# Two-block transformer on one core: expert weights and modulation sums as single-pass products, and a last group done by token halves

**Profile.** How to read it: one execution, slowest core, us unless ns; L and a number is a source line. 1 busy time by engine, 2 the same in 40 slices (tenths; PEclk the granted TensorE clock), 3 DMA queues, 4 the chain that set the end, 5 groups by cost and what they waited for, 6 DMA issues and landing times.

```text
span 3485.8 us, 41837 instructions
## 1 busy us (share of the span) xinstructions
PE 3426.2 (98%) x15760; PEld 2822.5 (81%) x15760; DVE 2248.6 (65%) x2053; ACT 1394.9 (40%) x1077; POOL 482.1 (14%) x293
## 2 busy tenths in 40 slices
PE   8999999999999999999998999999999999999998
PEld 7888888877887888778887888888888888888886
DVE  6664546787887887754575493445666655555556
ACT  6343434343333333443554344443333333333333
POOL 0000005200000000100000187663000000000000
PEclk9999999999999999999999999999999999999999
DMA  7555556788888888744454456767566565555552
GB/s 264 193 190 181 190 190 253 296 309 307 316 309 295 305 313 305 249 149 165 157 204 167 167 212 219 237 236 269 220 229 228 196 225 205 198 199 204 200 198 108
DMA packets 148934, 789.17 MB, mean 226 GB/s; under 512 B 14316, under 2 KB 47356, under 8 KB 61656
## 3 DMA queue, kind: packets, MB, share of 16 engines
q1 hardware_dynamic: 85680, 610.47, 48.1%
q0 software_dynamic: 25840, 145.80, 11.4%
q10 hardware_dynamic: 37312, 31.46, 2.8%
HBM read 751.96 MB, written 35.71 MB: 226 GB/s over the span
## 4 chain that ended last, share of the span: by engine, by line
PE 89%; DVE 4%; issue 2%; ACT 2%; DMA 1%; DVEq 0%; ACTq 0%; SPq 0%; POOLq 0%
PE ps L1757 28%; PE ps L1759 27%; PE ps L1758 27%; PE ps L1785 2%; PE ps L2252 2%; ACT hi L531 1%; DVE adaacc L1265 1%; DMA adaraw<-in_w_ada 1%; PE ps L1951 1%; DVE lo L999 1%; DVE y L1680 0%; PE ps L1887 0%; PE ps L1864 0%; PE ps L2073 0%; PE ps L1875 0%
## 5 line engine op out<-in xcount | busy, mean ns | idle before, releaser
L531 ACT CAST hi<-raw 128x2048 fp32r<-128x2048 f32 x576 | 1099.7, 1910 | 1857.0 <-PE ps L1759 1842.4
L999 DVE TENSOR_TENSOR lo<-raw,hi 128x2048 fp32r<-128x2048 f32 x500 | 1145.0, 2291 | 870.8 <-ACT hi L531 857.3
L1757 PE MATMUL ps<-hi,hTh 128*128 128x512 f32 x3040 | 1203.0, 396 | 0.7 <-DVE hTl L1007 0.7
L1759 PE MATMUL ps<-hi,hTl 128*128 128x512 f32 x3040 | 1186.2, 390 | 0.0
L1758 PE MATMUL ps<-lo,hTh 128*128 128x512 f32 x3040 | 1185.3, 390 | 0.0
L1757 PEld LDWEIGHTS ps<-hi,hTh 128*128 128x128 f32 x3040 | 572.5, 188 | 125.5 <-issue 9.5
L1759 PEld LDWEIGHTS ps<-hi,hTl 128*128 128x128 f32 x3040 | 571.8, 188 | 120.4
L1758 PEld LDWEIGHTS ps<-lo,hTh 128*128 128x128 f32 x3040 | 572.8, 188 | 114.3
L1757 PE MATMUL ps<-hi,pactTh 128*128 128x512 f32 x992 | 389.6, 393 | 2.8 <-DVE y L1680 2.6
L390 POOL TENSOR_TENSOR lo<-raw,hi 128x2048 fp32r<-128x2048 f32 x76 | 360.1, 4744 | 224.8 <-ACT hi L531 224.8
L1759 PE MATMUL ps<-hi,pactTl 128*128 128x512 f32 x992 | 386.5, 390 | 0.0
(11 more groups left out here) (349 smaller groups left out, 2288.1 us busy)
## 6 DMA issues: line engine op xcount, KB each, us to landing
raw<-in_w_peer SPq DMA_DIRECT2D x256, 1024.0 KB, 4.8
raw<-in_w_ffn SPq DMA_DIRECT2D x132, 1024.0 KB, 6.6
adaraw<-in_w_ada POOLq DMA_DIRECT2D x96, 1024.0 KB, 7.1
raw<-in_w_first SPq DMA_DIRECT2D x88, 1024.0 KB, 4.8
raw<-in_w_second SPq DMA_DIRECT2D x72, 1024.0 KB, 4.8
raw<-in_w_merge SPq DMA_DIRECT2D x28, 1024.0 KB, 5.0
w_scratch<-wst ACTq DMA_DIRECT2D x32, 512.0 KB, 3.3
wc<-w_scratch POOLq DMA_DIRECT2D x32, 512.0 KB, 4.7
```

What stands on the lines that cost most here:

```text
L531: nc.scalar.copy(hi[:, s, :], raw[:, s, :]).then_inc(hi_done, 1)
L999: V.tensor_tensor(lo[:, s, :], raw[:, s, :], hi[:, s, :].bitcast(F32), ALU.subtract).then_inc(lo_done, 1)
L1757: T.matmul(out, th[stat], hi[:, s, cut], start=start, stop=False)
L1759: return T.matmul(out, tl[stat], hi[:, s, cut], start=False, stop=stop)
```

**Starting point.**

| | before |
|---|---|
| median of three runs | 3481.17 us |
| the profiled execution: its own time, its span | 3487.38 us, 3485.8 us |
| granted PE clock, mean (1 is 2.4 GHz) | 0.993 |
| busy share of PE, DVE, ACT, POOL | 98%, 65%, 40%, 14% |
| chain that ended last: PE, DVE, ACT | 89%, 4%, 2% |
| stretch 700 to 1470 us (modulation beside the FFN): PE, DVE busy; DMA share | 765.33 us, 623.66 us; 0.82 |
| stretch 2160 to 2390 us (groups with expert weights): PE, DVE, POOL busy; DMA share | 230.00 us, 110.68 us, 148.17 us; 0.71 |
| stretch 3474 to 3486 us (the end): PE, DVE, ACT busy; DMA share | 0.00 us, 6.67 us, 1.54 us; 0.47 |

**Reference program.**

```python
mod = silu(c) @ w_ada + b_ada                 # (1, 12288): shifts, scales and gates, 6 x 2048
sh1, sc1, ga1, sh2, sc2, ga2 = jnp.split(mod, 6, axis=-1)
...
w = jax.nn.softmax(vs, axis=-1)               # vs, e: 128 chosen experts of a token, their scores and numbers
...
act = gelu(jnp.einsum('thkd,td->thk', u[e], h)) * w
y = jnp.einsum('thk,thkd->td', act, vt[e])
...
x = x + ga2 * y
out = x * rsqrt(mean(x * x, axis=-1) + 1e-6) * g_final
```

**Change tried.** Three parts. (1) One step now makes the weights of 4 tokens: the weights are split into a leading part and a rest, the second one-hot is multiplied by both, and one matmul of 256 columns in float32r gives both halves; ACT copies the leading half out, DVE adds the rest, ACT stores one step later. There are 64 steps instead of 32, so `EARLY` goes from 17 to 25 (24 early down-groups, 7 groups in turn). ACT's exponential of the choice stands two pieces earlier. (2) A modulation split is rounded by ACT, its rest taken by DVE, and summed by four float32r matmuls instead of two of float32. (3) At the end, DVE first multiplies all of y by `ga2` and adds it to x (eight instructions), then takes the last group's chunks from PSUM, scaled, straight into x; each chunk is multiplied by `g_final` when its squares are done, the last chunk is done by token halves, and ACT scales and SP stores by halves too.

```diff
-W_GROUPS = SEQ // 32
+W_GROUPS = SEQ // 16
...
-    oh = at("oh", [P, 2, 2, 8, P], F32, A + 24 * K)
-    wst = at("wst", [P, 2, 8, P], F32, A + 16 * K)
+    oh1 = at("oh1", [P, 2, 4, P], F32R, A + 24 * K)
+    oh2 = at("oh2", [P, 2, 4, 2, P], F32R, A + 28 * K)
+    whi = at("whi", [P, SEQ], F32R, A + 50 * K)
+    wst = at("wst", [P, 2, 4, P], F32, A + 16 * K)
...
+    weight_parts = ps[:, 4:6, :].rearrange("p b (t e n) -> p (b t) e n", t=2, e=2)
...
-            for c in range(4):
-                sp.wait_ge(sem("final"), 2 * c + 2)
-                cut = slice(512 * c, 512 * c + 512)
-                sp.dma_start(t["out"].rearrange("(k p) d -> p k d", p=P)[:, :, cut], x[:, :, cut])\
+            def store(k, cut):
+                sp.dma_start(t["out"].rearrange("(k p) d -> p k d", p=P)[:, k, cut], x[:, k, cut])\
                     .then_inc(sem("out_st"), 16)
+
+            sp.wait_ge(sem("final"), 1)
+            store(0, slice(1536, D))
+            sp.wait_ge(sem("final"), 2)
+            store(0, slice(0, 1536))
+            sp.wait_ge(sem("final"), 3)
+            store(1, slice(1536, D))
+            sp.wait_ge(sem("final_act"), 1)
+            store(1, slice(0, 1536))
...
+            def ada_hi(a, u):
+                act.wait_ge(sem("ada_sum"), 16 * a + 16)
+                if not isinstance(a, int) or a >= 1:
+                    act.wait_ge(sem("ada_mm"), a)
+                nc.scalar.copy(adah[:], adaacc[:, u]).then_inc(sem("ada_hi"), 1)
...
+                    if j == 8:
+                        ada_hi(b + 2, u)
...
+            early_group(EARLY_TOP - 2, 0, choice_exp)
+            early_group(EARLY_TOP - 1, 1, lambda s: None)
+
+            def weights_out(n, v):
+
+                act.wait_ge(sem("weights_mm"), n + 1)
+                if not isinstance(n, int) or n >= 2:
+                    act.wait_ge(sem(f"w_st{v}"), 8 * (n - v))
+                nc.scalar.copy(wst[:, v], weight_parts[:, :, 0]).then_inc(sem("weights_out"), 1)
+
+            def store_weights(n, v):
+
+                act.wait_ge(sem("w_sum"), n + 1)
+                rows = slice(4 * n, 4 * n + 4) if isinstance(n, int) else bass.ds(4 * n, 4)
                 act.dma_start(w_d[rows].rearrange("t (a b) -> a t b", b=N_KEYS), wst[:, v]).then_inc(sem(f"w_st{v}"), 16)
 
+            def weights_by(n, v):
+                weights_out(n, v)
+                if not isinstance(n, int) or n >= 1:
+                    store_weights(n - 1, 1 - v)
+
             for u in range(2):
-                early_group(EARLY_TOP + u, u, lambda s: weights_out(2 * u + s // 2, s % 2, u == 0 and s < 2))
+                early_group(EARLY_TOP + u, u, lambda s: weights_by(4 * u + s, s % 2))
             with act.Fori(EARLY_TOP // 2 + 1, (EARLY - 1) // 2) as m:
                 for u in range(2):
-                    early_group(2 * m + u, u,
-                                lambda s: weights_out(4 * m + (2 * u + s // 2 - 2 * EARLY_TOP), s % 2, False))
+                    early_group(2 * m + u, u, lambda s: weights_by(8 * m + (4 * u + s - 4 * EARLY_TOP), s % 2))
...
+                if s == 0:
+                    store_weights(SEQ // 4 - 1, 1)
...
+            def last_squares(k):
+                act.wait_ge(sem("x_ready"), 4 + k)
+                act.wait_ge(sem("sq_done"), 8 * 5 + 5 + k)
+                nc.scalar.activation(gst[:, k], x[:, k, 1536:D], ACT.Square, accum_out=sq[:, k, 3:4])\
+                    .then_inc(sem("sq_done"), 1)
+
+            def tile_root(k):
+                act.wait_ge(sem("ms_done"), 6 + k)
+                nc.scalar.activation(rstd[:, 0, k:k + 1], ssum[:, k:k + 1], ACT.Sqrt).then_inc(sem("root_done"), 1)
+
+            last_squares(0)
+            tile_root(0)
+            last_squares(1)
+            tile_root(1)
+            act.wait_ge(sem("rstd_done"), 7)
+            nc.scalar.activation(x[:, 1, 0:1536], x[:, 1, 0:1536], ACT.Copy, scale=rstd[:, 1, 1:2])\
+                .then_inc(sem("final_act"), 1)
...
+            def ada_lo(a, u):
+                dve.wait_ge(sem("ada_hi"), a + 1)
+                V.tensor_tensor(adal[:, u], adaacc[:, u], adah[:].bitcast(F32), ALU.subtract).then_inc(sem("ada_lo"), 1)
...
-            def one_hots(i, v, first):
-                if not first:
-                    dve.wait_ge(sem("weights_mm"), 2 * i + (v - 1))
-                tok = slice(16 * i + 8 * v, 16 * i + 8 * v + 8) if isinstance(i, int) else bass.ds(16 * i + 8 * v, 8)
-                row = iota[:].rearrange("p (o b) -> p o b", o=1).to_broadcast([P, 8, P])
-                for e in range(2):
-                    key = picksT[:, e, tok].rearrange("p (t o) -> p t o", o=1).to_broadcast([P, 8, P])
-                    ins = V.tensor_tensor(oh[:, v, e], row, key, ALU.is_equal)
-                ins.then_inc(sem("one_hots_raw"), 1)
-                dve.wait_ge(sem("one_hots_raw"), 2 * i + (v + 1))
-                weight = picksT[:, 2, tok].rearrange("p (t o) -> p t o", o=1).to_broadcast([P, 8, P])
-                V.tensor_tensor(oh[:, v, 1], oh[:, v, 1], weight, ALU.mult).then_inc(sem("one_hots"), 1)
-
-            one_hots(0, 0, True)
-            one_hots(0, 1, True)
-            with dve.Fori(1, SEQ // 16) as i:
+            rests = ps[:, 7, SEQ:2 * SEQ]
+            step(V.tensor_copy(whi[:], picksT[:, 2]))
+            step(V.tensor_tensor(rests, picksT[:, 2], whi[:].bitcast(F32), ALU.subtract))
+            step(V.tensor_copy(picksT[:, 2], whi[:].bitcast(F32)))
+
+            def one_hots(n, v):
+                if not isinstance(n, int) or n >= 2:
+                    dve.wait_ge(sem("weights_mm"), n - 1)
+                tok = slice(4 * n, 4 * n + 4) if isinstance(n, int) else bass.ds(4 * n, 4)
+                row = iota[:].rearrange("p (o b) -> p o b", o=1).to_broadcast([P, 4, P])
+                first, second, weight = (picksT[:, e, tok].rearrange("p (t o) -> p t o", o=1).to_broadcast([P, 4, P])
+                                         for e in range(3))
+                rest = rests[:, tok].rearrange("p (t o) -> p t o", o=1).to_broadcast([P, 4, P])
+                V.tensor_tensor(oh2[:, v, :, 0], row, second, ALU.is_equal)
+                V.tensor_tensor(oh1[:, v], row, first, ALU.is_equal).then_inc(sem("one_hots_raw"), 1)
+                dve.wait_ge(sem("one_hots_raw"), n + 1)
+                chosen = oh2[:, v, :, 0].bitcast(F32)
+                V.tensor_tensor(oh2[:, v, :, 1], chosen, rest, ALU.mult).then_inc(sem("one_hots_lo"), 1)
+                dve.wait_ge(sem("one_hots_lo"), n + 1)
+                V.tensor_tensor(oh2[:, v, :, 0], chosen, weight, ALU.mult).then_inc(sem("one_hots"), 1)
+
+            def weights_sum(n, v):
+                dve.wait_ge(sem("weights_out"), n + 1)
+                V.tensor_tensor(wst[:, v], wst[:, v], weight_parts[:, :, 1], ALU.add).then_inc(sem("w_sum"), 1)
+
+            one_hots(0, 0)
+            one_hots(1, 1)
+            weights_sum(0, 0)
+            with dve.Fori(1, SEQ // 8) as i:
                 for v in range(2):
-                    one_hots(i, v, False)
+                    one_hots(2 * i + v, v)
+                    weights_sum(2 * i + (v - 1), 1 - v)
+            weights_sum(SEQ // 4 - 1, 1)
...
-            for j in range(4):
-                peer_down(PEER_GROUPS - 1, j, 4 * QUADS - 3 + j)
-                if j == 0:
-                    dve.wait_ge(sem("tail_in"), 48)
-                dve.wait_ge(sem("y_sum"), 4 * PEER_GROUPS - 1 + j)
-                cut = slice(512 * j, 512 * j + 512)
-                step(V.tensor_tensor(y[:, :, cut], y[:, :, cut], ga2[:, cut].rearrange("p (o n) -> p o n", o=1)
-                                     .to_broadcast([P, TOK, 512]), ALU.mult))
-                V.tensor_tensor(x[:, :, cut], x[:, :, cut], y[:, :, cut], ALU.add).then_inc(sem("x_ready"), 1)
-            stats(5)
-            dve.wait_ge(sem("rstd_done"), 6)
+            def gain_of(c, k0, k1):
+                return ga2[:, 512 * c:512 * c + 512].rearrange("p (o n) -> p o n", o=1).to_broadcast([P, k1 - k0, 512])
+
+            def last_chunk(c, k0, k1):
+                cut = slice(512 * c, 512 * c + 512)
+                b = 6 if c % 2 == 0 else 2
+                step(V.tensor_tensor(y[:, k0:k1, cut], ps[:, b + k0:b + k1, :], gain_of(c, k0, k1), ALU.mult))
+                dve.sem_inc(sem("y_sum"), 1)
+                V.tensor_tensor(x[:, k0:k1, cut], x[:, k0:k1, cut], y[:, k0:k1, cut], ALU.add).then_inc(sem("x_ready"), 1)
+
+            def gained(c):
+                dve.wait_ge(sem("sq_done"), 8 * 5 + 2 * c + 2)
+                cut = slice(512 * c, 512 * c + 512)
+                gain = gfin[c // 2][:, 512 * (c % 2):512 * (c % 2) + 512].rearrange("p (o n) -> p o n", o=1)\
+                    .to_broadcast([P, TOK, 512])
+                step(V.tensor_tensor(x[:, :, cut], x[:, :, cut], gain, ALU.mult))
+
+            def tile_mean(k):
+                dve.wait_ge(sem("sq_done"), 8 * 5 + 7 + k)
```

(112 more changed lines are left out.)

**Forecast.** The prediction took PE to bound the kernel nearly everywhere; 28 us from weights passes plus 11 us from modulation, less 1 us at the end, made 38 us saved, so 3443 us, range 3434 to 3456.

**Outcome.** The edit saved 0.61% of the run time.

| | before | after |
|---|---|---|
| median | 3481.18 us (3480.73 to 3481.82) | 3459.05 us (3457.51 to 3463.71) |
| ratio, 95% interval | | 0.9939 (0.9921 to 0.9956) |
| span of the profiled execution | 3485.8 us | 3455.9 us |

The change gains 22.1 us by the medians (15 to 28 by the interval) of the 38 that were forecast. Single traces are therefore read here for where time goes, stage by stage, and timed ratios for how much.

A forecast was written before the change was run, and what follows sets the result against it.

The forecast's parts named there:

- Bound by PE: Nearly the whole kernel: PE sets the time, being 98% busy and 89% of the chain of waits.
- Weights passes, 28 us: Expert-weights steps: passes for 256 tokens fall from 57.6 us to 28.9 us, about 28 us saved.
- The spacing of a 256-column pass: Expert-weights steps: a single-pass 256-column product takes 0.113 us, like the old 128-column pass.
- a ring that does not fit: Weights steps: PE-ACT-DVE-PE ring makes PE wait; at 1.2 us a step 77 us lost, 3520 us; slower overall 0.04.
- weight loads that hold a pass to 0.19 us: Weights steps: weight loads hold each pass to 0.19 us, giving 3463 us; no separate chance given.
- Modulation, 11 us: Modulation sums: 48 passes take 10.9 us instead of 24.2; less overlap at the ends, 11 us saved.
- PE time removed counts, unless a new wait replaces it: Whole kernel: time taken off PE shortens the kernel except where a new wait appears; savings 28 and 11 us.
- 1.5 us for the first down-group: First down-group: the last weights, stored behind a further cast, may delay it by 1.5 us.
- the earlier exponential: ACT's exponential of the choice: its earlier place may return about as much as the 1.5 us delay.
- The end, 1 us lost: End of the kernel: a 5 us stall against 4 us returned by a shorter finish, net 1 us lost.
- The stall of PE: End, third chunk's products: PE ready at about 3459.9 us, bank busy until about 3464.9; PE stalls 5 us.
- the finish after PE's last product: End: the finish lasts some 10.5 us after PE's end instead of 14.8 us, returning 4 us.

**Why the prediction was wrong.**

**The main cause of the outcome.** The change gained because PE has fewer passes to do, as forecast: in the trace a weights step costs 0.50 us for four tokens instead of 1.80 us for eight, 25.6 us in all. It gained 22 us instead of 38 mainly because the new weights steps come with a longer early order of the expert groups: its down-groups cost more than groups done in turn, and PE waits for the first of them. That took back 8.5 us in the trace of the change and 11.2 in that of the weights part alone, where the forecast put about nothing. The weights part alone gained 17 us on the chip (ratio 0.9952) where 28 were forecast; the modulation part alone gained 9 us (0.9974) where 11 were; the end alone lost 3.6 us (1.0011) where 1 was. The product of the three ratios, 0.9937, is the measured 0.9939 within the intervals.

**Bound by PE: right.** PE is 98% busy before and after, and 89% and 88% of the chain that ended last.

**Weights passes, 28 us: the passes nearly right, the gain not.** The spacing of a 256-column pass was taken as 0.113 us from a row of the same form; it came out at 0.125 us (0.50 over 4), and the saving at 25.6 us. That DVE's and ACT's work fits into a piece was right: no wait of PE appears at the 64 steps. The two rivals, a ring that does not fit and weight loads that hold a pass to 0.19 us, are both excluded by the 5.94 us of a piece with its step, against 5.44 for the piece alone.

**Modulation, 11 us: within the interval, in part by luck.** The part alone saved 9 us, between 6 and 12. By the starts of ACT's roundings in the two traces the changed kernel gains about 1.1 us at a split, 13 us for twelve, more than the 11 counted. But the extra work of ACT and DVE did not all have slack: in the first FFN group PE waits 6.2 us in all for the hidden values, against 3.1 before (3.8 to 6.3 in four traces with this part, 2.3 to 4.1 in four without). No run isolates the cause of that wait.

**The failed step: "PE time removed counts, unless a new wait replaces it".** The new waits were put at 1.5 us for the first down-group, offset by about as much from the earlier exponential, and at nothing for the rest. The sum treated the weights steps as passes to be taken away. It left out that twice as many steps move eight more expert groups into the early order, and that this order is dearer.

- In a down-group of the early order, DVE takes the next piece's rest, which waits for ACT's rounding, before it adds the finished chunk to y. So PSUM comes free just as PE needs it. PE stops 0.2 us once in nearly every group, and a group takes some 0.5 us longer than it need (23.2 us against 22.7 with the two calls swapped). The price stood in the trace of the kernel before: its down-groups take 23.2 us too, and with the 21.8 us of an up-group that makes 45.0, where a group done in turn takes 44.4. Eight more early groups in the kernel before, with nothing else changed, made it 7 us slower (ratio 1.0019); the trace shows 5.7 us of that, of which 2.0 are the longer wait at the first down-group and about 3.7 the groups. Swapping the two calls in the changed kernel, so that DVE adds the chunk first, removed these waits and brought it from 3459.05 to 3443.67 us. That is more than the eight groups cost, since it mends all 24.
- At the first down-group PE waits 3.0 us for its first product, not the forecast 1.5, and the granted clock is 0.61 in the 3.5 us behind it: 4.2 us lost in the trace. With the last weights stored earlier the wait fell to 1.5 us and the trace gained 3.2 us there, though the medians show no gain; with eight more early groups and no late store PE waited 2.2 us. So both the late store and the longer early order seem to have a share; how the wait divides between them stays open. The earlier exponential returned 2.0 us.

With the weights part alone the trace accounts for the shortfall: 25.6 us saved by the passes and 2.0 by the exponential, less 7.3 at the first down-group and 3.9 around the down-groups behind it, is 16.4 us, against 17 timed. With the whole change the same two losses are 4.2 and 4.3 us.

**The end, 1 us lost: direction right, size too small.** The stall of PE was foreseen at 5 us and measured at 4.8, and its cause, eight DVE instructions ahead of the first chunk, is what the trace shows. Two terms were mis-sized. The first eight products after the stall took 3.52 us instead of 1.81, as the granted clock was 0.53 there. And the finish after PE's last product took 11.5 us (3444.4 to 3455.9), not 10.5, a figure for which the prediction gave no working: DVE took up the last half-chunk only at 3445.77 us, 1.4 us after PE. Together the end lost 3.4 us in the trace of the change, and 4.6 us in that of the end alone.

**What stays open.** By the two traces the change gains 29.9 us, by the medians 22.1. The 7.8 us between them come from where the two profiled executions lie: the kernel before 6.2 us above its median, the changed kernel 1.5 us below. Part of this can be placed. In its first FFN group the profiled kernel before waited 3.1 us ahead of the first modulation sum, and the granted clock behind it was 0.50:

```profile
785.00:790.00 5.00, 4.71 (x7) 1.35 (x8) 4.65 (x4) 0.00 (x0) 0.53 (x1) 0.50 0.98 342
```

Three kernels with the same code there (the weights part alone, the end alone, eight more early groups) waited 1.4 us at that point and kept a clock of 1.00, and they were 2.7 to 4.7 us faster over the whole of the modulation sums. So of the 13.7 us that the two traces differ by there, some 9 to 11 are the change's, in line with the 9 us timed.

**What to carry to other kernels.**

When a change moves work into another stage's order, price that stage's period from its own rows (here 23.2 us for a down-group, against 22.7 us with its wait removed) before taking the saved passes as gained. An engine that frees a buffer should, where it can, do so before it waits for anything else: two swapped calls were worth 15 us here by the medians, two thirds of what the whole change gained, and 11 us in the trace. And a wait of the busy engine costs more than its length when the clock falls behind it.

**What the runs showed of the hardware.**

A 256-column pass in the single-pass type with a full 128 x 128 stationary costs 0.125 us beside the 0.227 us of a 512-column one. The weight load of such a pass lasts 189 ns in the profile, longer than the pass's share, so the loads overlap one another, and here they did not set the pace.

The granted clock was 0.53 in the 2.5 us after the wait of 4.8 us at the end, 0.61 in the 3.5 us after the wait of 3.0 us at the first down-group, and 0.55 in 6.5 us after a wait of 4.9 us there with the weights part alone; after waits of 1.5 and 2.2 us at the same place of other kernels it was 1.00. So the price of a wait can be more than its length: the first down-group cost 4.2 us more than before with a wait of 3.0 us, and 7.3 us more with one of 4.9. The Trainium skill, on its page "TensorE: Matmul & The Clock Gate", Part 1, says that the gate passes either half or all of the clock's pulses, depending on how busy PE has been; the traces agree, with products 0.43 us apart at half and 0.227 us at full clock.
